# The last down panel taken apart by row tile, and part of the last layer norm given to TensorE

**Profile.** The page is one execution under the profiler, slowest core; times in us unless marked ns, Lnnn a source line. Parts: engine busy times, 40 slices in busy tenths (PEclk is TensorE's granted clock), DMA queues, the critical chain, the costliest instruction groups (busy, mean ns, idle before and its releaser), DMA issues.

```text
span 3567.9 us, 43530 instructions
## 1 busy us (share of the span) xinstructions
PE 3466.4 (97%) x18351; PEld 2846.2 (80%) x18351; DVE 1885.7 (53%) x2642; ACT 1443.0 (40%) x1614; POOL 144.3 (4%) x82
## 2 busy tenths in 40 slices
PE   6999999999899999999999999999999999999997
PEld 3677777777887768888888888878998788888886
DVE  2553445532766655457544554464445665445545
ACT  3223333432554543535433443343444444334432
POOL 0000000000000000005000000040000050000000
PEclk9999999999999999999999999999999999999999
DMA  8643333354332265454555555545444455555553
GB/s 337 245 165 132 140 130 119 118 201 177 104 123 95 95 262 183 171 209 163 209 197 189 189 189 189 189 171 189 177 154 163 167 183 211 196 189 189 189 192 126
DMA packets 90782, 626.07 MB, mean 175 GB/s; under 512 B 10326, under 2 KB 11351, under 8 KB 17755
## 3 DMA queue, kind: packets, MB, share of 16 engines
q1 hardware_dynamic: 85472, 606.72, 47.1%
q10 hardware_dynamic: 5116, 16.57, 1.2%
HBM read 621.15 MB, written 2.10 MB: 175 GB/s over the span
## 4 chain that ended last, share of the span: by engine, by line
PE 92%; DVE 3%; ACT 2%; DMA 1%; issue 1%; SPq 0%; DVEq 0%; ACTq 0%
PE PS L594 15%; PE PS L514 14%; PE PS L515 14%; PE PS L520 14%; PE PS L600 8%; PE PS L534 4%; PE PS L541 4%; PE PS L535 4%; PE PS L625 2%; PE PS L615 2%; DMA raw<-in_weights 1%; PE PS L752 1%; PE PS L739 1%; PE PS L896 1%; PE PS L697 1%
## 5 line engine op out<-in xcount | busy, mean ns | idle before, releaser
L1684 DVE TENSOR_TENSOR wlo<-raw,whi 128x2048 fp32r<-128x2048 f32 (+1 forms) x484 | 1103.6, 2283 | 1146.2 <-ACT whi L1185 1135.9
L1185 ACT ACTIVATE whi<-raw 128x2048 fp32r<-128x2048 f32 (+1 forms) x484 | 911.3, 1886 | 1063.0 <-PE PS L520 613.4
L594 PE MATMUL PS<-xm,whi 128*128 128x512 f32 x2384 | 652.4, 395 | 2.3 <-DVE xm L1700 1.6
L594 PEld LDWEIGHTS PS<-xm,whi 128*128 128x128 f32 x2384 | 407.1, 189 | 59.5 <-DVE xm L1700 4.4
L600 PEld LDWEIGHTS PS<-xm,wlo 128*128 128x128 f32 x2432 | 372.0, 189 | 51.1
L514 PE MATMUL PS<-whi,hid_hi 128*128 128x512 f32 x1024 | 398.7, 389 | 0.0
L515 PE MATMUL PS<-whi,hid_lo 128*128 128x512 f32 x1024 | 398.4, 389 | 0.0
L600 PE MATMUL PS<-xm,wlo 128*128 128x256 f32 x2432 | 385.5, 281 | 0.0
L520 PE MATMUL PS<-wlo,hid_hi 128*128 128x512 f32 x1024 | 273.7, 389 | 0.0
L520 PEld LDWEIGHTS PS<-wlo,hid_hi 128*128 128x128 f32 x1024 | 192.2, 188 | 39.9
L515 PEld LDWEIGHTS PS<-whi,hid_lo 128*128 128x128 f32 x1024 | 192.3, 188 | 39.8
(11 more groups left out here) (338 smaller groups left out, 5110.3 us busy)
## 6 DMA issues: line engine op xcount, KB each, us to landing
raw<-in_weights SPq DMA_DIRECT2D x560, 1024.0 KB, 4.8
lnB<-in_ln ACTq DMA_DIRECT2D x4, 2048.0 KB, 9.2
raw<-in_weights SPq DMA_DIRECT2D x8, 768.0 KB, 4.1
X<-in_x SPq DMA_DIRECT2D x4, 1024.0 KB, 8.4
X<-in_x ACTq DMA_DIRECT2D x4, 1024.0 KB, 16.1
raw<-in_weights SPq DMA_DIRECT2D x8, 512.0 KB, 3.7
raw<-in_weights SPq DMA_DIRECT2D x4, 640.0 KB, 3.8
out_x<-X SPq DMA_DIRECT2D x4, 512.0 KB, 3.4
```

Source lines behind the costliest of these rows:

```text
L594: mm(PS[:, b, :], high_of(n, f), x(4 * k + c).rearrange("p s t -> p (s t)"), start=(k == 0 and c == 0), stop=False, skip_group_check=True)
L1185: return f(dst, src, ACT.Copy)
L1684: v.tensor_tensor(wlo[:, ring.place[n], 0:w], raw[:, ring.place[n], 0:w], whi[:, m % NH, 0:w], ALU.subtract).then_inc(lo_done, 1)
```

**Timings so far.**

| what | value |
|---|---|
| median of 3 runs | 3571.73 us (3570.81 to 3574.83) |
| the profiled execution | 3569.67 us, span 3567.9 us |
| granted TensorE clock, mean | 0.992 |
| TensorE busy (matmul) | 3466.4 us, 97% |
| VectorE busy | 1885.7 us, 53% |
| ScalarE busy | 1443.0 us, 40% |
| GpSimd busy | 144.3 us, 4% |
| chain that ended last, by engine | PE 92%; DVE 3%; ACT 2%; DMA 1%; issue 1% |

**Task.**

```python
LN_EPS = 1e-5
DEEPNORM_ALPHA = (2 * DEPTH) ** 0.25

def layer_norm(x, g, b):
    xf = x.astype(jnp.float32)
    mu = jnp.mean(xf, axis=-1, keepdims=True)
    xc = xf - mu
    var = jnp.mean(xc * xc, axis=-1, keepdims=True)
    y = xc * lax.rsqrt(var + LN_EPS) * g.astype(jnp.float32) + b.astype(jnp.float32)
    return y.astype(x.dtype)

def sqrelu_mlp(x, w_up, w_down):
    h = jax.nn.relu(x @ w_up)
    return (h * h) @ w_down          # w_down is 8192 x 2048

# second_block, last step of its last layer:
x = layer_norm(DEEPNORM_ALPHA * x + sqrelu_mlp(x, mlp_w_up[i], mlp_w_down[i]),
               ln_mlp_g[i], ln_mlp_b[i])
```

**Patch.**

- The last panel of the last down projection (layer 1, half 1, p = 3) is done by a new function `rows_apart` instead of `rows_panel`. Its first five weight tiles go as before; for the last three it first does the products of row tile 0 with all three, and then those of row tile 1.
- VectorE finishes row tile 0 by itself (add, statistics, mean, reciprocal deviation), norms three of its pieces, and then does the same for row tile 1.
- Four of the eight pieces, `SUMMED`, are multiplied by the gain on VectorE after their own panel (`gain_on`). Behind the last panel TensorE forms gain*x - mean*gain for them in PSUM, by a product of the identity with X and one of a diagonal of the negative means with the gain, all in plain fp32. VectorE then norms each with one instruction from PSUM.
- ScalarE and GpSimd have no part of the last norm. Eight output transfers of 256 KB take the place of four of 512 KB.

```diff
+LAST_ORDER = ((0, 0), (1, 0), (3, 0), (3, 1), (2, 0), (0, 1), (1, 1), (2, 1))
+SUMMED = ((2, 0), (0, 1), (1, 1), (2, 1))
...
+        mdiag = at("mdiag", B[5], [P, TT, P])
...
+            def rows_apart(key, tiles, x, banks, held):
+                tiles = list(tiles)
+                nth = {}
+
+                def tile_rows(k, t):
+                    n, o = nth[k], PS[:, banks[t], :]
+                    end = k == len(tiles) - 1
+                    for c in range(4):
+                        xh, xl = x(4 * k + c, t)
+                        cols = slice(c * PW, (c + 1) * PW)
+                        mm(o, xh, high_of(n, cols), start=(k == 0 and c == 0), stop=False)
+                        mm(o, xl, high_of(n, cols), start=False, stop=False)
+                    if t == 0:
+                        low(n)
+                    for c in range(4):
+                        xh, _ = x(4 * k + c, t)
+                        last = mm(o, xh, low_of(n, slice(c * PW, (c + 1) * PW)), start=False, stop=(end and c == 3))
+                    if end:
+                        psum.mark((*key, t))
+                        last.then_inc(bank_full[banks[t]], 1)
+                    return last
+
+                steps = [(k, t) for k in range(len(tiles) - held) for t in range(2)]
+                steps += [(k, t) for t in range(2) for k in range(len(tiles) - held, len(tiles))]
+                for k, t in steps:
+                    if t == 0:
+                        nth[k] = weight(tiles[k])
+                    if k == 0:
+                        open_bank((*key, t), banks[t])
+                    last = tile_rows(k, t)
+                    if t == 1:
+                        used_with(nth[k], (*key, 1)) if k == len(tiles) - 1 else used(nth[k], last)
...
+                        if (layer, half, p) == (1, 1, 3):
+                            rows_apart(("down", 1, 1, 3), down_tiles(1, 1, 3),
+                                       lambda kc, t: (hid_hi[:, kc, t * P:(t + 1) * P], hid_lo[:, kc, t * P:(t + 1) * P]),
+                                       (2, 3), NH)
+                            continue
...
             mlp(1)
+            gain = lnB[:, 0]
+            pe.wait_ge(gained, len(SUMMED))
+            for i, (c, t) in enumerate(SUMMED):
+                open_bank(("sum", c, t), (0, 1, 4, 5)[i])
+                mm(PS[:, (0, 1, 4, 5)[i], :], ident[:], X[:, t, c * PW:(c + 1) * PW], start=True, stop=False)
+            for i, (c, t) in enumerate(SUMMED):
+                pe.wait_ge(mean_diag, t + 1)
+                last = mm(PS[:, (0, 1, 4, 5)[i], :], mdiag[:, t, :], gain[:, c * PW:(c + 1) * PW], start=False, stop=True)
+                psum.mark(("sum", c, t))
+                last.then_inc(bank_full[(0, 1, 4, 5)[i]], 1)
...
-            for c in range(4):
-                sp.wait_ge(out_dve, (2, 4, 5, 6)[c])
-                if c > 1:
-                    sp.wait_ge(out_pool, c - 1)
-                sp.dma_start(out[:, :, c * PW:(c + 1) * PW], X[:, 0:TT, c * PW:(c + 1) * PW]).then_inc(out_done, 16)
-            sp.wait_ge(out_done, 16 * 4)
+            for i, (c, t) in enumerate(LAST_ORDER):
+                sp.wait_ge(out_dve, i + 1)
+                sp.dma_start(out[:, t, c * PW:(c + 1) * PW], X[:, t, c * PW:(c + 1) * PW]).then_inc(out_done, 16)
+            sp.wait_ge(out_done, 16 * len(LAST_ORDER))
...
-            def normed_last():
-                act.wait_ge(row_stats, 8)
-                for c in (2, 3):
-                    x = X[:, 1, c * PW:(c + 1) * PW]
-                    f(x, x, ACT.Identity, bias=nmr[:, 1:2], scale=hrs[:, 1:2]).then_inc(hat0, 1)
...
+            def gain_on(p):
+                if p == 0:
+                    dve.wait_ge(ln_in, 16 * 4)
+                for c, t in SUMMED:
+                    if c == p:
+                        x = X[:, t, c * PW:(c + 1) * PW]
+                        v.tensor_tensor(x, x, lnB[:, 0, c * PW:(c + 1) * PW], ALU.mult).then_inc(gained, 1)
...
                     for p in range(4):
+                        if (layer, half, p) == (1, 1, 3):
+                            continue
                         add_to_x(("down", layer, half), p, 1.0 if half else ALPHA, half == 1)
+                        if (layer, half) == (1, 1):
+                            gain_on(p)
...
-            moments(3)
-            dve.wait_ge(row_stats, 8)
+            def last_rows(t):
+                b = full(("down", 1, 1, 3, t))
+                x = X[:, t, 3 * PW:]
+                C(v.scalar_tensor_tensor(x, x, 1.0, PS[:, b, :], ALU.mult, ALU.add))
+                v.bn_stats(bn[:, t, 3, :], x).then_inc(part_stats, 1)
+                dve.wait_ge(part_stats, 8 * 3 + 7 + t)
+                C(v.bn_aggr(mv[:, t, :], bn[:, t]))
+                x, z, w = ms[:, t:t + 1], zrow[:, t:t + 1], nt[:, t:t + 1]
+                v.tensor_scalar(mdiag[:, t, :], ident[:], mv[:, t, 0:1], -1.0, ALU.mult, ALU.mult).then_inc(mean_diag, 1)
+                C(v.tensor_scalar(x, mv[:, t, 1:2], 1.0, LN_EPS, ALU.mult, ALU.add))
+                C(v.tensor_scalar(w.bitcast(I32), x.bitcast(I32), 1, None, ALU.logical_shift_right))
+                C(v.tensor_scalar(z.bitcast(I32), w.bitcast(I32), -1.0, float(0x5F3759DF), ALU.mult, ALU.add))
+                for c in (-3.0, -12.0, -768.0):
+                    C(v.scalar_tensor_tensor(w, z, x, z, ALU.mult, ALU.mult))
+                    C(v.scalar_tensor_tensor(z, w, c, z, ALU.add, ALU.mult))
+                C(v.tensor_scalar(hrs[:, t:t + 1], z, -1.0 / 8192, None, ALU.mult))
+
+            def last_piece(c, t):
+                x, g = X[:, t, c * PW:(c + 1) * PW], lnB[:, :, c * PW:(c + 1) * PW]
+                if (c, t) in SUMMED:
+                    b = full(("sum", c, t))
+                    v.scalar_tensor_tensor(x, PS[:, b, :], hrs[:, t:t + 1], g[:, 1], ALU.mult, ALU.add).then_inc(out_dve, 1)
+                    return
+                C(v.scalar_tensor_tensor(x, x, mv[:, t, 0:1], g[:, 0], ALU.subtract, ALU.mult))
+                v.scalar_tensor_tensor(x, x, hrs[:, t:t + 1], g[:, 1], ALU.mult, ALU.add).then_inc(out_dve, 1)
+
             dve.wait_ge(ln_in, 16 * 4)
-            for i, (c, t) in enumerate(((0, 0), (0, 1), (1, 0), (1, 1), (2, 0), (3, 0))):
-                x, g = X[:, t, c * PW:(c + 1) * PW], lnB[:, :, c * PW:(c + 1) * PW]
-                v.scalar_tensor_tensor(x, x, mv[:, t, 0:1], g[:, 0], ALU.subtract, ALU.mult).then_inc(centred, 1)
-                dve.wait_ge(centred, i + 1)
-                v.scalar_tensor_tensor(x, x, hrs[:, t:t + 1], g[:, 1], ALU.mult, ALU.add).then_inc(out_dve, 1)
+            last_rows(0)
+            for c, t in LAST_ORDER[:3]:
+                last_piece(c, t)
+            last_rows(1)
+            for c, t in LAST_ORDER[3:]:
+                last_piece(c, t)
...
-            pool.wait_ge(ln_in, 16 * 4)
-            for c in (2, 3):
-                x = X[:, 1, c * PW:(c + 1) * PW]
-                pool.wait_ge(hat0, c - 1)
-                nc.gpsimd.tensor_tensor(x, x, lnB[:, 0, c * PW:(c + 1) * PW], ALU.mult).then_inc(scaled, 1)
-                n += 1
-                pool.wait_ge(scaled, n)
-                nc.gpsimd.tensor_tensor(x, x, lnB[:, 1, c * PW:(c + 1) * PW], ALU.add).then_inc(out_pool, 1)
```

More of the change, by code:

```diff
@@ L437, in program @@
         mean_ready = sem("mean_ready")
-        hat, hat0 = sem("hat"), sem("hat0")
+        hat = sem("hat")
         scaled, x_ready = sem("scaled"), sem("x_ready")
-        centred, out_dve, out_pool = sem("centred"), sem("out_dve"), sem("out_pool")
+        out_dve = sem("out_dve")
+        gained, mean_diag = sem("gained"), sem("mean_diag")
         high_at, half_at = {}, {}
@@ L1665, in _ @@
             mlp(1)
-            normed_last()
             assert parted[0] == len(ring.parted)
```

**Effect.** About level: a run takes 0.32% less time than it did.

In 13 runs of each kernel the median went from 3574.83 to 3562.26 us. The ratio is 0.9968 with a 95% interval of 0.9961 to 0.9976: 0.32% faster, or 11.4 us of the 3574.83, with 8.6 to 13.9 us as bounds. The profiled execution took 3560.61 us with a span of 3558.8 us. TensorE was busy for 3475.6 us (98%), GpSimd for 137.7 us.

What follows compares the result with a forecast made beforehand. TensorE was taken to bound the kernel until its last panel ends, then VectorE alone. VectorE ending 8.2 us earlier and a few tenths from the last transfer made about 8.4: 3571.7 - 8.4 = 3563.3 us, range 3560.8 to 3566.5.

Steps and rivals of the forecast that it cites:

- The panel does not grow: Last panel: same products; the eighth tile's low part is there at 3535.04, TensorE wants it only after about 3538.
- VectorE done with row tile 0 0.3 us after the panel: End of last panel: VectorE, after row tile 0's statistics and three pieces, is free near 3547.3, some 0.3 us after it.
- The gain products fit into gaps of 3.15 us: Earlier panels: the two gain products in a panel take about 0.6 us each in VectorE's 3.15 us gaps.
- Eight fp32 products of 0.51 us: Behind the last panel: TensorE's eight are done near 3551.2, just before VectorE has the deviation, so they cost nothing.
- The last transfer saves a few tenths: Final output write: the last transfer is half as large, 256 KB, and may save a few tenths of a us.
- the small ones might queue: Final output write: the transfers come at 0.77 us intervals and may queue; no size given.
- The rival with GpSimd: Last norm, a follow-up's rival: GpSimd's absence made the change faster; without it the tail falls 5 us or more; no chance given.

**Why the prediction was right.**

The 256 rows are two row tiles of 128, each with four pieces of 512 columns to norm. The tail is the time from the last product of the last panel to the end of the span: 20.9 us before and 11.0 us in the changed kernel, 9.8 less.

The forecast was 3563.3 us from 3571.73, 0.24% faster, with 3560.8 to 3566.5 as range; measured were 3562.26 from 3574.83, 0.32% faster (0.24% to 0.39%). The direction and the mechanism hold; one term of the sum was too small, and two steps beside the sum were wrong without effect. That the absolute time came within 1.0 us of the forecast is in part luck: the saving was forecast as 8.4 us and measured as 11.4 (8.6 to 13.9), and the 13 runs put the kernel before 3.1 us above the 3571.73 that the forecast started from.

**The main cause.** VectorE used to do 17.1 us of work after the last product, and the kernel ended only when that was written out. It now does 8.5, since it starts on row tile 0 8.1 us before the panel ends, which moves all of that row tile's work but 0.3 us under the panel, and since half the pieces need one instruction in place of two. The largest part is the order of the products: with row tile 0's products taken first for only one weight tile in place of three, and nothing else changed, VectorE ended 13.9 us behind the panel, 5.4 later, and the time from the last product to the end of the span was 16.5 us in place of 11.0.

**How the 9.8 us are made up.** Of VectorE's 8.6 us less, taking row tile 0 first for three weight tiles is 5.4 (measured as above), and the products on TensorE are 2.8 (without them VectorE ended 11.3 us behind the panel). Taking ScalarE and GpSimd out of the norm is 0.9 (with the norm of the kernel before all on VectorE it ended 16.2 us behind in place of 17.1). That makes 9.1, and the 0.5 over is the price of a second round of statistics, as each row tile now has its own. That is an estimate from two of these runs and was not measured alone: from its first addition of the last panel to its end VectorE had 19.4 us of work without the products, and 17.6 in the kernel before with the whole norm on it, so the second round is about 1.8 us of work, and 1.3 of them fill a wait that VectorE had between the row tiles. The last 1.25 us are the transfer: 3.8 to 2.55 from VectorE's end to the end of the span.

**The panel does not grow: right.** The worry was that three held tiles (weight tiles kept until row tile 0 has its products with all three) leave TensorE without a split tile. The last tile's low part was there at 3535.8, its first use is at 3538.53, and TensorE's products follow without a gap up to the last one at 3547.76 (busy for 21.7 us of the last 21.7). VectorE waited 3.86 us for the bank of row tile 0.

**VectorE done with row tile 0 0.3 us after the panel: right.** It began row tile 1 at 3548.04, 0.28 us behind the last product at 3547.76. The forecast had it end 8.9 us behind the panel, and it ended 8.5 behind: the four instructions from PSUM come at 0.68 us, not 0.77.

**The gain products fit into gaps of 3.15 us: wrong, without effect.** The forecast put VectorE's multiplications by the gain, two in one panel, into its waits between two splits. They come behind a panel, where VectorE also adds the panel to X and takes the statistics. Before, a gap of 0.50 us was left there; with the two products there was none, and the next split started 0.6 us later against the panel:

```profile
3504.35 0.69 DVE L2127 BATCH_NORM_STATS2 bn<-X 128x6 f32<-128x512 f32 x1
3505.55 2.29 DVE L1684 TENSOR_TENSOR wlo<-raw,whi 128x2048 fp32r<-128x2048 f32 x1 [0.50 <-ACT whi L1185]
```

```profile
3505.09 0.69 DVE L2174 BATCH_NORM_STATS2 bn<-X 128x6 f32<-128x512 f32 x1
3505.70 1.27 DVE L2186 TENSOR_TENSOR X<-X,lnB 128x512 f32<-128x512 f32 x2
3506.89 2.29 DVE L1731 TENSOR_TENSOR wlo<-raw,whi 128x2048 fp32r<-128x2048 f32 x1
```

TensorE didn't feel it: it was busy for all of the 22 us from 3504 to 3526.

**Eight fp32 products of 0.51 us: wrong, without effect.** These are the products by which TensorE forms gain*x - mean*gain for four pieces. The group of 64 records with 32.6 us of busy time was read as 64 products. A plain fp32 product over 512 columns leaves two records, so it takes about 0.9 us: four products take 3.6 us in the trace of the changed kernel. They end 6.9 us behind the panel and not 4.2, and so not before VectorE has row tile 1's deviation (4.3 us behind it) but 2.6 us after that. VectorE takes the first result at 3553.53, when the first product of the second four had closed its bank at about 3551.9, and the last one closes at 3554.6, with VectorE needing it near 3555.6. The step held with about 1 us to spare, much less than it seemed. The Trainium skill ("FP8 and Floating Point Precision", TensorE Precision Notes) says that true fp32 takes four passes through the array. The trace agrees roughly: 0.86 to 0.9 us against 0.227 for one product of the kind that the panel uses, on operands split into a high and a low part.

**The last transfer saves a few tenths: the mis-sized term.** The forecast gave eight transfers of 256 KB in place of four of 512 KB a few tenths. The stretch from VectorE's end to the end of the span became 1.25 us shorter (3.8 to 2.55). With the old four transfers in the changed kernel it would have become longer: 5.65 us in one profiled run. All 2.10 MB then went at about 385 GB/s once row tile 1's first piece was normed, while with eight transfers 0.79 MB are gone by then and each of the last five lands 2.0 to 2.2 us after its issue. The forecast took its saving from the size of the last transfer alone. Its doubt that the small ones might queue didn't come true, but only just: 256 KB every 0.68 us are 385 GB/s, the rate at which the large ones went when they queued. By that estimate VectorE work taken off the last four pieces would not all come back as time.

**The rival with GpSimd: not the cause.** In the kernel before, VectorE's norm instructions slowed beside GpSimd's:

```profile
3552.33 0.75 DVE L2299 SCALAR_TENSOR_TENSOR X<-X,hrs,lnB 128x512 f32<-128x512 f32 x1
3552.50 1.70 POOL L2327 TENSOR_TENSOR X<-X,lnB 128x512 f32<-128x512 f32 x1 [641.97 <-ACT X L1572]
3553.00 1.75 DVE L2297 SCALAR_TENSOR_TENSOR X<-X,mv,lnB 128x512 f32<-128x512 f32 x1
3554.28 1.59 POOL L2330 TENSOR_TENSOR X<-X,lnB 128x512 f32<-128x512 f32 x1
3554.79 1.63 DVE L2299 SCALAR_TENSOR_TENSOR X<-X,hrs,lnB 128x512 f32<-128x512 f32 x1
```

Four VectorE instructions of 1.6 to 1.75 us in place of 0.75 cost 3.8 us, and GpSimd did two pieces for it, worth two pairs of 1.45 us on VectorE. The net loss is 0.9 us, as measured with the whole norm on VectorE. The Trainium skill ("SBUF — State Buffer", SBUF: two separate sides) tells of a pair of ports that a GpSimd instruction that reads SBUF and a VectorE instruction with two SBUF inputs can only hold one at a time. The trace agrees: the two slow VectorE instructions shown end at 3554.75 and 3556.42, each 0.55 us behind the end of a GpSimd instruction (3554.20 and 3555.87), and once GpSimd is idle they take 0.75 us.

**What to carry to other kernels.**

Where one engine is busy up to the end and another has serial work behind it, order the last products so that one part of the output is complete early, and finish that part under the rest: here three of eight weight tiles were held and nothing was added to the products, for 5.4 us. Then send each part off as soon as it is done, since in a short tail the write-out is bounded by bytes as much as by latency (here 2.55 us behind the last norm instruction, against 5.65 with transfers that waited for both row tiles). Before pricing an instruction by a group of records, count the calls in the code and see how many records one call leaves. And before placing work into an engine's gap, look at the gap at that very place: between two splits VectorE had 3.15 us, behind a panel 0.50.

**What the runs showed of the hardware.**

- A plain fp32 product with 512 columns takes about 0.9 us on TensorE, nearly four times the 0.227 us of a product on the split operands, and stands as two records in the trace.
- TensorE's granted clock falls in a short pause near the end. In the changed kernel with row tile 0 taken first for only one weight tile it waited 3.5 us for the second diagonal of the means; the view of stretches (length, TensorE busy and records, granted clock, DMA share, GB/s) shows 0.50, the level of 1.2 GHz, right behind it:

```profile
3551.00:3552.40 1.40, 1.33 (x4) 1.00 0.41 155
3552.40:3555.80 3.40, 0.00 (x0) 0.95 0.46 170
3555.80:3558.00 2.20, 2.16 (x3) 0.50 0.00 0
3558.00:3561.00 3.00, 2.18 (x4) 0.85 0.27 102
```

  Its last six records took 4.34 us; at the changed kernel's 3.60 us for eight they would be 2.7. That did not reach VectorE, which took its last bank after 3561. In the changed kernel the products follow the panel directly and the granted clock stays at 1.00 until they end.
- The four transfers of 512 KB landed 3.0 to 3.4 us after issue when spaced by 2.9 us (the kernel before with the norm on VectorE alone), and up to 4.9 us in the changed kernel, where the last three were issued within 1.6 us. In the changed kernel with its eight transfers of 256 KB the last five, spaced by about 0.68 us, landed in 2.0 to 2.2 us, but the first three in 3.3, 2.9 and 2.3 us. Why those took longer isn't known: with row tile 0 taken first for one weight tile none of the eight took over 2.3.
